# Down-projections by seven half-size block products, in a feed-forward of three parts

**Profile.** The page is one execution under the profiler, slowest core; times in us unless marked ns, Lnnn a source line. Parts: engine busy times, 40 slices in busy tenths (PEclk is TensorE's granted clock), DMA queues, the critical chain, the costliest instruction groups (busy, mean ns, idle before and its releaser), DMA issues.

```text
span 1461.8 us, 34670 instructions
## 1 busy us (share of the span) xinstructions
PE 1395.3 (95%) x14005; PEld 1299.8 (89%) x14005; DVE 720.4 (49%) x1256; ACT 479.2 (33%) x706; POOL 596.9 (41%) x329
## 2 busy tenths in 40 slices
PE   6998998988999999999999999988999999999998
PEld 5896767767999999999999977757999999999998
DVE  5646888874535443024442376667365430144411
ACT  4375333322333222222223321227433321222221
POOL 3322333322426554445543364422255554355441
PEclk9999999999999999999999999999999999999999
DMA  6417899979323222333312566542223323332122
GB/s 185 130 54 243 296 327 322 366 270 307 94 64 96 86 79 87 94 89 90 90 57 69 143 164 157 148 115 60 69 87 90 90 76 90 101 87 86 54 84 74
DMA packets 246246, 192.56 MB, mean 132 GB/s; under 512 B 12129, under 2 KB 205106, under 8 KB 246058
## 3 DMA queue, kind: packets, MB, share of 16 engines
q1 hardware_dynamic: 244561, 188.31, 41.9%
q10 hardware_dynamic: 1181, 1.44, 0.4%
q0 software_dynamic: 400, 1.32, 0.3%
HBM read 173.03 MB, written 6.04 MB: 122 GB/s over the span
## 4 chain that ended last, share of the span: by engine, by line
PE 74%; DVE 3%; issue 2%; ACT 1%; DMA 0%; POOL 0%; SPq 0%; ACTq 0%; DVEq 0%; POOLq 0%
PE banks L1810 64%; PE banks L2243 2%; PE banks L2076 2%; PE banks L1827 1%; PE banks L2015 1%; PE banks L1957 1%; PE banks L2192 1%; DMA u_sh<-u 0%; DVE k_grp L1300 0%; SPq L610 0%; ACTq L1106 0%; PE banks L2048 0%; PE banks L1965 0%; PE banks L2246 0%; DVE sb L1363 0%
## 5 line engine op out<-in xcount | busy, mean ns | idle before, releaser
L683 POOL TENSOR_TENSOR w_l<-w_raw,w_h 128x1024 fp32r<-128x1024 f32 (+2 forms) x195 | 439.3, 2255 | 411.9 <-ACT w_h L830 397.1
L1810 PE MATMUL banks<-xa_h,w_h 128*128 128x272 f32 x1856 | 388.1, 290 | 4.4 <-DVE tmp L1633 3.3
L1810 PE MATMUL banks<-xa_h,w_l 128*128 128x272 f32 x1856 | 385.2, 289 | 0.0
L1810 PE MATMUL banks<-xa_l,w_h 128*128 128x272 f32 x1856 | 383.6, 288 | 0.0
L1810 PEld LDWEIGHTS banks<-xa_h,w_h 128*128 128x128 f32 x1856 | 292.9, 189 | 6.7 <-issue 5.5
L1810 PEld LDWEIGHTS banks<-xa_l,w_h 128*128 128x128 f32 x1856 | 292.3, 189 | 0.0
L1810 PEld LDWEIGHTS banks<-xa_h,w_l 128*128 128x128 f32 x1856 | 290.4, 189 | 0.0
L830 ACT ACTIVATE w_h<-w_raw 128x1024 fp32r<-128x1024 f32 (+2 forms) x193 | 185.1, 961 | 200.2 <-PE banks L1810 199.9
L1810 PE MATMUL banks<-h_h,w_h 128*128 128x272 f32 x928 | 193.1, 289 | 0.3 <-DVE x L1572 0.3
L1810 PE MATMUL banks<-h_h,w_l 128*128 128x272 f32 x928 | 192.6, 289 | 0.0
L1810 PE MATMUL banks<-h_l,w_h 128*128 128x272 f32 x928 | 191.9, 288 | 0.0
(11 more groups left out here) (302 smaller groups left out, 1650.8 us busy)
## 6 DMA issues: line engine op xcount, KB each, us to landing
w_raw<-in_w_up SPq DMA_DIRECT2D x88, 512.0 KB, 3.7
k_grp<-in_cache_k SPq DMA_DIRECT2D x128, 256.0 KB, 4.4
v_pg<-in_cache_v SPq DMA_DIRECT2D x120, 256.0 KB, 5.1
w_raw<-in_w_in SPq DMA_DIRECT2D x24, 512.0 KB, 6.4
w_raw<-in_w_down SPq DMA_DIRECT2D x32, 384.0 KB, 3.1
w_raw<-in_w_pw SPq DMA_DIRECT2D x24, 512.0 KB, 3.7
w_raw<-in_w_down SPq DMA_DIRECT2D x32, 320.0 KB, 3.0
w_raw<-in_w_out SPq DMA_DIRECT2D x8, 512.0 KB, 5.6
```

Of the source, the lines that this page charges most:

```text
L683: g.tensor_tensor(w_l[:, slot, 0:n], w_raw[:, slot, 0:n], w_h[:, slot, 0:n].bitcast(F32), ALU.subtract).then_inc(s_lo, 1)
L1810: ins = mm(out[:, half, 0:HT], w, v[:, half * HT:(half + 1) * HT], start=first and t == 0 and n == 0, stop=last and t == phase.tiles - 1 a ...
```

**Timings so far.**

- median of 3 runs: 1466.68 us (1465.96 to 1468.69)
- profiled execution, span: 1461.8 us
- TensorE busy: 1395.3 us, 95%
- VectorE busy: 720.4 us, 49%
- ScalarE busy: 479.2 us, 33%
- GpSimd busy: 596.9 us, 41%
- chain of waits: TensorE 74% of the span, 64% on the matmuls of line 1810
- matmuls of line 1810 with the hidden activations: 3 x 928

**Computes.**

```python
def conv_ffn(x, hist, norm_g, w_up, conv_w, w_down):
    gate, val = jnp.split(rmsnorm(x, norm_g) @ w_up, 2, axis=-1)
    gconv, new_hist = causal_dwconv(gate, hist, conv_w)      # width 3
    return (jax.nn.silu(gconv) * val) @ w_down, new_hist     # 2816 -> 1024, added to x
```

**Modification.** The down-projection of a part is no longer made block by block with 4 (two row halves x two column halves) products but by Winograd's form of Strassen's scheme, with 7. The blocks: output channels in pairs (two blocks of 128 give 4 pairs `p`), hidden tiles in halves by even and odd tile, tokens in halves of 272. Each product has k/2 hidden tiles, 3 passes and 272 columns, and the matmul itself is as before (128x128 by 128x272).

- Hidden activations: seven half-size operands in the place of four. Four token sums (`tt`, 272 columns) are made by VectorE in each turn of the up-projection, and high and low parts of all seven are stored (`hs_h`, `hs_l`) by five calls of ScalarE and five of VectorE for two hidden tiles.
- Weights: four weight sums (`weight_sum`) per pair by VectorE, and seven half-size blocks, of k/2 x 128 columns, are split: all high parts by ScalarE, all low parts by GpSimd (`by_vector` is empty).
- Results: seven reads of 272 columns by VectorE per pair (`product_read`), add or subtract to `x`, in the place of two of 544. Products 2, 4, 5 and 6 continue in a bank that a read must have left first.
- The feed-forward goes in three parts of 6, 8 and 8 hidden tiles in the place of 12 and 10. Some buffers are moved.

The diff, cut to its core:

```diff
-HALF = (12, 10)
+PARTS = (6, 8, 8)
+PART0 = (0, 6, 14)
+LASTP = len(PARTS) - 1
+KP = max(PARTS) // 2
+FOLD = 4
+NEWS = 5
+FOLD_BANKS = ((0, 1, 2), (4, 5, 3))
...
+    def slots(self, p):
+
+        return 2 * (p % 2), 2 * (p % 2) + 1
+
+    def loaded(self, p):
+
+        return 16 * (self.load0 + p // 2 + 1)
...
+        def raw_block(pd, p, b):
+
+            k, (one, two) = pd.k, pd.slots(p)
+            first, second = pieces_of(w_raw[:, one, 0:k * P], k), pieces_of(w_raw[:, two, 0:k * P], k)
+            return (first[:, 0], first[:, 1], in_tiles(w_s2[:, 0:k * P // 2]), second[:, 0],
+                    in_tiles(w_s1[:, 0:k * P // 2]), second[:, 1], first[:, 1])[b]
...
+            def load_pair(pd, p, src):
+
+                for n, j in enumerate(pd.slots(p)):
+                    if p < 2:
+                        sp.wait_ge(s_lo, pd.before.lo(pd.before.turns - 1, j) + 1)
+                    else:
+                        sp.wait_ge(s_lo, pd.lo_after[p - 2, 6])
+                    sp.dma_start(w_raw[:, j, 0:pd.k * P].rearrange("p (k n) -> p k n", n=P), src(2 * p + 1 - n))\
+                      .then_inc(s_raw[j], 16)
...
+            def folded_low(pd, p, b):
+
+                if b in pd.by_vector(p):
+                    return
+                pool.wait_ge(s_hi, pd.block(p, b) + 1)
+                g.tensor_tensor(in_tiles(half_slot(w_l, b, pd.k)), raw_block(pd, p, b),
+                                in_tiles(half_slot(w_h, b, pd.k)).bitcast(F32), ALU.subtract).then_inc(s_lo, 1)
...
+                    def low_ahead(i, j, last):
+                        if last and j:
+                            folded_low(pd, 0, 2 * j - 2)
+                            folded_low(pd, 0, 2 * j - 1)
+                        else:
+                            ahead(split_low, pu, i, j, last)
...
+            def folded_high(pd, p, b):
+
+                act.wait_ge(s_slab, pd.freed(p, b))
+                summed = {2: 2, 3: 3, 4: 1, 6: 4}.get(b)
+                if summed:
+                    act.wait_ge(s_sum, pd.sum0 + 4 * p + summed)
+                else:
+                    act.wait_ge(s_raw[pd.slots(p)[b // 5]], pd.loaded(p))
+                A(in_tiles(half_slot(w_h, b, pd.k)), raw_block(pd, p, b), ACT.Copy).then_inc(s_hi, 1)
...
+                            if b == 0:
+                                tokens(i, 0, 1, tmp[:, 0, 0:HT])
+                                act.wait_ge(s_tok, i * 4 + (tb + 1))
+                                tokens(i, 1, 1, tt[:, 3, :])
...
+                                tokens(i, 2, 2, tmp[:, 1, :])
+                                act.wait_ge(s_tok, i * 4 + (tb + 3))
+                                tokens(i, 4, 2, tt[:, 0:2, :].rearrange("p s t -> p (s t)"))
+                                act.wait_ge(s_tok, i * 4 + (tb + 4))
+                                tokens(i, 6, 1, tt[:, 2, :])
...
+            def weight_sum(pd, p, n):
+
+                one, two = pd.slots(p)
+                a11, a12, s2, a21, s1, a22, _ = (raw_block(pd, p, b) for b in range(7))
+                if n == 1:
+                    dve.wait_ge(s_raw[two], pd.loaded(p))
+                    if p:
+                        dve.wait_ge(s_hi, pd.block(p - 1, 4) + 1)
+                        dve.wait_ge(*low_done(pd, p - 1, 4))
+                    V.tensor_tensor(s1, a21, a22, ALU.add).then_inc(s_sum, 1)
+                elif n == 2:
+                    dve.wait_ge(s_raw[one], pd.loaded(p))
+                    if p:
+                        dve.wait_ge(s_hi, pd.block(p - 1, 2) + 1)
+                        dve.wait_ge(*low_done(pd, p - 1, 2))
+                    dve.wait_ge(s_sum, pd.sum0 + 4 * p + 1)
+                    V.tensor_tensor(s2, s1, a11, ALU.add).then_inc(s_sum, 1)
+                elif n == 3:
+                    dve.wait_ge(s_sum, pd.sum0 + 4 * p + 1)
+                    V.tensor_tensor(a21, a11, a21, ALU.add).then_inc(s_sum, 1)
+                else:
+                    dve.wait_ge(s_sum, pd.sum0 + 4 * p + 2)
+                    dve.wait_ge(s_lo, pd.lo_after[p, 1])
+                    V.tensor_tensor(a12, s2, a12, ALU.add).then_inc(s_sum, 1)
...
+            def product_read(pd, p, n):
+
+                al, de, ga = FOLD_BANKS[p % 2]
+                chunk, half, bank_at, op = ((1, 0, al, ALU.add), (1, 0, de, ALU.add), (0, 0, al, ALU.subtract),
+                                            (0, 1, ga, ALU.add), (0, 1, al, ALU.subtract), (0, 0, ga, ALU.add),
+                                            (1, 1, al, ALU.add))[n]
+                dst = x[:, 2 * p + chunk, half * HT:(half + 1) * HT]
+                dve.wait_ge(s_slab, pd.block(p, n) + 1)
+                if n in (1, 4, 5):
+                    dve.wait_ge(s_xe, pd.add0 + NEWS * p + {1: 1, 4: 4, 5: 3}[n])
+                V.tensor_tensor(dst, dst, banks[:, bank_at, 0:HT], op).then_inc(s_xe if n < 5 else s_xnew, 1)
...
+                for p in range(FOLD):
+                    more, before = p + 1 < FOLD, normed if p else None
+                    between(p)
+                    product_read(pd, p, 0)
+                    if more:
+                        weight_sum(pd, p + 1, 1)
+                        weight_sum(pd, p + 1, 2)
+                    if before:
+                        square_added(before, 2 * p - 2)
+                    product_read(pd, p, 1)
+                    product_read(pd, p, 2)
+                    if more:
+                        weight_sum(pd, p + 1, 3)
+                    product_read(pd, p, 3)
+                    if more:
+                        vector_low(pd, p + 1, 2)
+                    if before:
+                        gained_low(before, 2 * p - 2)
+                    product_read(pd, p, 4)
+                    if more:
+                        weight_sum(pd, p + 1, 4)
+                    if before:
+                        square_added(before, 2 * p - 1)
+                    product_read(pd, p, 5)
+                    if before:
+                        gained_low(before, 2 * p - 1)
+                    if more:
+                        vector_low(pd, p + 1, 4)
+                    product_read(pd, p, 6)
...
+                    def low_of(i, at, n, src, event):
+
+                        dve.wait_ge(s_hhi, i * NEWS + (hb + event))
+                        V.tensor_tensor(hs_l[:, ds(i, 1), at:at + n, :].rearrange("p a s t -> p (a s t)"), src,
+                                        hs_h[:, ds(i, 1), at:at + n, :].rearrange("p a s t -> p (a s t)").bitcast(F32),
+                                        ALU.subtract).then_inc(s_hlo, 1)
...
+                    def turn(i, last=False):
+                        chunk(i, 0, last)
+                        V.tensor_tensor(tt[:, 3, :], tmp[:, 0, 0:HT], tmp[:, 0, HT:T], ALU.subtract).then_inc(s_tok, 1)
+                        low_of(i, 0, 1, tmp[:, 0, 0:HT], 1)
+                        low_of(i, 1, 1, tt[:, 3, :], 2)
+                        if last:
+                            dve.wait_ge(s_sl, l * FC + PART0[part] + 2 * i + 1)
+                            for n in (1, 2, 3):
+                                weight_sum(pd, 0, n)
+                        chunk(i, 1, last)
+                        V.tensor_tensor(tt[:, 0, :], tmp[:, 0, HT:T], tmp[:, 1, HT:T], ALU.subtract).then_inc(s_tok, 1)
+                        dve.wait_ge(s_tok, i * 4 + (tb + 2))
+                        V.tensor_tensor(tt[:, 1, :], tt[:, 0, :], tmp[:, 0, 0:HT], ALU.subtract).then_inc(s_tok, 1)
+                        low_of(i, 2, 2, tmp[:, 1, :], 3)
+                        dve.wait_ge(s_tok, i * 4 + (tb + 3))
+                        V.tensor_tensor(tt[:, 2, :], tt[:, 1, :], tmp[:, 1, 0:HT], ALU.add).then_inc(s_tok, 1)
+                        low_of(i, 4, 2, tt[:, 0:2, :].rearrange("p s t -> p (s t)"), 4)
+                        low_of(i, 6, 1, tt[:, 2, :], 5)
...
+            def product(pd, p, n, hb):
+
+                al, de, ga = FOLD_BANKS[p % 2]
+                out = banks[:, (al, de, al, ga, al, ga, al)[n], 0:HT]
+                at, event = ((0, 1), (2, 3), (5, 4), (4, 4), (1, 2), (6, 5), (3, 3))[n]
+                pe.wait_ge(*low_done(pd, p, n))
+                if n == 0:
+                    if p == 0:
+                        pe.wait_ge(s_free, pd.before.group1 - 1)
+                    elif p >= 2:
+                        pe.wait_ge(s_xnew, pd.group0 + 2 * (p - 1))
+                if n in (2, 4, 5, 6):
+                    pe.wait_ge(s_xe, pd.add0 + NEWS * p + {2: 1, 4: 3, 5: 4, 6: 5}[n])
+                for i in range(pd.k // 2):
+                    if p == 0:
+                        pe.wait_ge(s_hlo, hb + NEWS * i + event)
+                    tile = slice(i * P, (i + 1) * P)
+                    wh, wl = half_slot(w_h, n, pd.k)[:, tile], half_slot(w_l, n, pd.k)[:, tile]
+                    for m, (w, v) in enumerate(((wh, hs_h), (wh, hs_l), (wl, hs_h))):
```

(151 more changed lines are left out.)

332 lines of the change are left out of this document (194 added, 138 removed).

**Estimate beforehand.** TensorE was taken to bound the kernel in both stages touched, busy throughout. 1466.7 - 33 (matmuls removed) + 16 (six up-stage ends) + 2 (steady pairs) = about 1452 us, between 1440 and 1464.

**Outcome.** Slower: a run takes 2.2% more time than it did.

The changed kernel takes 1500.91 us (median of 4 runs, 1498.89 to 1501.49) against 1467.68 us before (median of 4 runs, the three of the table above and one more): 1.0222 times as long, with a 95% interval of 1.0208 to 1.0237. It is 33 us slower.

A forecast was written before the change was run, and what follows sets the result against it.

The forecast's parts named there:

- Removed work: Down-projections: seven products in place of eight leave 1848 of 2112 matmuls; 264 x 0.125 = 33 us off the path.
- GpSimd's half-size low parts: Down-projection pairs: seven subtractions of 1.09 or 1.34 us, 7.6 and 9.4 us per pair, against TensorE's 7.9 and 10.5.
- The 2 us allowed for steady stages: Down-projection pairs: they run nearly at TensorE's pace, so only 2 us in all is lost.
- six such ends: Where up stages end, TensorE's third product waits for VectorE's first read: 2.3 to 3.3 us each, about 16 us.
- The tail: VectorE's work after an up stage, ahead of its first read: about 5.5 us; TensorE has 2.25 or 3 us to fill it.
- a low part of 544 columns: VectorE's low parts where an up stage ends, counted at 0.75 to 1.14 us per 544 columns.
- The other side as named: GpSimd's half-size subtractions cost 1.59 and 1.84 us, pairs last 11.1 and 12.9, 64 us more: near 1514; slower: chance 0.07.

**Why the prediction was wrong.**

The forecast was 1452 us, between 1440 and 1464; the kernel took 1500.9. It was the sum of 33 us of matmuls saved, 16 us lost where six up stages end and 2 us lost in the pairs of the down-projections.

- **The main cause.** VectorE's added token sums are held up by GpSimd's subtractions for the up-projection weights, and through ScalarE they shift the next of these subtractions over a copy of VectorE's (together called the hold here). With only those subtractions cut to 8 columns, and all the rest of the change in place, the kernel took 1466.3 us, 34.6 us less; the same cut in the kernel before brought 4.5 us. With the subtractions whole and the token sums left out instead it took 1476.7 us. The trace shows how: a token sum of 272 columns takes 1.85 us in place of 0.44 since it starts under a subtraction of 2.4 us; ScalarE's next weight copy waits for it; the subtraction that follows then lies over a copy of 32 columns, whose mean goes from 0.44 to about 1.4 us. In all it makes VectorE's unchanged instructions 98 us longer (1000.9 against 902.9 us busy). VectorE loses most of the time it had in hand for the gates (98.6 us of waiting before, 32.6 us after) and reaches each of the six ends of an up stage late.
- **Removed work: right in number.** 264 matmuls went (14005 to 13741); at 0.125 us each they are worth 33 us. In the middle of the stages TensorE still does 82 matmuls in 10 us, so that is their worth at the full clock.
- **GpSimd's half-size low parts, about 1.09 and 1.34 us each, just below TensorE's pace: right enough.** They took 1.13 us for 384 columns and 1.46 to 1.63 us for 512, so a pair of 512 columns is at TensorE's pace of 10.5 us and not below it. TensorE's weight loads waited for them 1.3 us in the whole kernel. The 2 us allowed for steady stages did not hold everywhere. In the first down stage TensorE was idle for 2.6 us, after ScalarE had spent 5.4 us on small copies between weight copies and GpSimd had stood idle for 5.2 us behind it. In the up stages TensorE waited for `tmp` 6.7 us in all in place of 3.3.
- **The step that failed: "six such ends cost 2.3 to 3.3 us each, about 16 us".** The forecast counted VectorE's work from a `tmp` that starts when the up stage ends, as before (0.2 us after it). It starts 4.2 us after it (508.20 against 504.0), because the gate ahead of it was taken 3.6 us late and the chain from gate to `tmp`, 6.2 us, has no slack beside a value slab of 6 us. The six windows of 20 us hold 36.4 us of TensorE idle time, 6.1 us each, where the forecast had 16 us. Three weight sums ahead of the last gate are part of the lateness (with the four sums at 8 columns: 1494.0 us, 7 us less). The rest is the hold, and without it the sums make nothing late there: with GpSimd's subtractions cut, `tmp` at the first end again starts 0.2 us after the up stage ends, and windows at the same places hold 19.2 us of idle time, close to the 16. The tail was thus sized about right, and the lateness ahead of it was left out. A sign of it was in the forecast's own figures: a low part of 544 columns was taken as 0.75 to 1.14 us without asking why the mean was 1.14; with the subtractions cut in the kernel before it is 0.73.
- **Left out: the clock.** The sum had no term for it. Around each long wait the granted clock falls to half (in five of six windows of 20 us its mean is 0.83, so 6.8 us at half; in the sixth it is 0.74). That is 44 us at half and stretches TensorE's busy time by some 22 us, so it fell by 9 us and not by 33. Kept busy in the waits by 36 and 10 extra matmuls, TensorE stayed at the full clock and the kernel took 1494.0 us: the clock is worth about 7 us of the time. The other 15 us cost nothing by themselves, most likely since VectorE's reads and sums are due in that stretch in any case; that was not separated.
- **The other side as named: the wrong mechanism.** The kernel was to be slower, 1514 us, if GpSimd's half-size subtractions cost as much as those of 640 and 768 columns (1.59 and 1.84 us). They took 1.13 us and 1.46 to 1.63. That 1514 lies near the measured time is luck: GpSimd slowed VectorE, and by its old subtractions of 1024 columns in the up stages.

What stays open: with GpSimd's subtractions cut in both kernels, the changed one took 1466.3 us and the one before 1461.8. It is 4.5 us slower, where the forecast's sum has it 15 us faster (-33 + 16 + 2). In these two traces TensorE's idle time is up by 23.6 us, 6 us more than the forecast's 18, and its busy time is down by 17.5 us only and not by 33. The clock fits that: its mean is 0.98 against 0.988 over the span, and 0.91 in four of the six windows. No run took the tail of token sums and low parts, the hold and the clock away together, so the shares are not shown.

**What to carry to other kernels.**

Before giving VectorE an operation with two SBUF inputs, or a copy, look at what GpSimd does at that moment: here the price was the rest of GpSimd's instruction (1.85 us for an operation of 0.44), and ScalarE, which waited for the result, moved GpSimd's next instruction over VectorE's next copy. A saving of TensorE work in one stage is paid for where the stages meet: count the chain from the last result of one to the first operand of the other with the lateness the new work causes, and not from the instant that the old trace shows. Price a TensorE wait with the slow clock after it, but test it: here the granted clock alone would have said 22 us, and the run with TensorE kept busy showed 7 us of the 33.

**What the runs showed of the hardware.**

- A copy of 32 columns on VectorE that started under a GpSimd subtraction of 2.4 us took 2.06 us (the longest in the changed kernel 2.34 us), and 0.18 us on average with the subtractions cut. VectorE's multiplication with one input in PSUM took 0.72 us in both cases.
- The clock can fall without a long unbroken wait. With 36 extra matmuls in the wait, gaps of 0.7 and 1.1 us with three matmuls between them were left, and the clock went from 1.00 to 0.50 at 515.3. With GpSimd's subtractions cut, the gaps at the first end were 1.2 and 1.1 us, and the mean clock from 506 to 509 was 0.51.
